# Raw tokens of two tiles placed by element-wise transfers, with split totals and a reordered attention tail

### What is the reference?

```python
h = jnp.concatenate([meta, x], axis=1)
n = _rms(h, norm_mix_w[l]);  z = n @ w_in[l]
q, k, v, glu, g_att, g_conv = jnp.split(z, splits, axis=-1)
...                                     # differential attention y_att, gated convolution y_conv
m = jax.nn.sigmoid(g_att) * y_att + jax.nn.sigmoid(g_conv) * y_conv
h = h + m @ w_out[l]                    # the raw h is first needed here
n2 = _rms(h, norm_ffn_w[l])
...                                     # convolved feed-forward, added to h
```

### What does the change do?

There are three parts. TensorE no longer turns tiles three and four of the raw tokens, and VectorE no longer copies them; sixteen transfers issued by ScalarE, one in each gated unit and one in each head, write `hT` element by element from memory, and VectorE waits for all of them before the residual. Two totals of squares are taken of a high and a low half of the sum instead of float32 values. In the second block's attention tail some operations of TensorE, ScalarE and VectorE stand in another order.

```diff
+        shl = at("shl", [128, 2, T], f32r, start=temp_start)
...
+            def total_split(use, ps, nn):
+                pe.wait_ge(s_sl2, use)
                 for a in range(2):
+                    o, c, w = cut(a, nn)
+                    for x in range(2):
+                        ins = mm(ps[:, a, o:o + w], ones[:], shl[:, x, c:c + w], start=(x == 0), stop=(x == 1))
+                ins.then_inc(s_sqf, 1)
...
-            for t in range(2, TT):
-                pe.wait_ge(s_xin[t], 16)
-                raw_tokens(t, psS[t - 2])
-            pe.wait_ge(s_hm, 3)
             project(ALLP[2], 1, 0, X, 0, HT, None)
...
-            pe.wait_ge(s_hm, 4)
             project(ALLP[3], 1, 1, X, 0, HT, None)
...
-                    total(1, psP[1], T3, 16)
+                    total_split(1, psP[1], T3)
...
-                    total(use, psS[1], nn, after)
+                    total_split(use, psS[1], nn)
...
             out_tokens(0, 0, (0, 1))
             turn(2, 8, 2, 3)
+            out_tokens(1, 0, (0, 1))
+            turn(2, 9, 3, 4)
             out_tokens(0, 0, (2, 3))
-            turn(2, 9, 3, 4)
-            out_tokens(1, 0, (0, 1))
             weighted(2, 9)
...
+            def sum_hi(after, n_):
+                act.wait_ge(s_sa, after)
+                fn(shl[:, 0, 0:n_], sacc[:, 0, 0:n_], ACT.Copy).then_inc(s_sh2, 1)
...
+            def late_tokens(j):
+                t, c = 2 + j // KT, j % KT
+                act.dma_start(hT[:, c, NM + 128 * t:NM + 128 * (t + 1)],
+                              A["x"][0][128 * t:128 * (t + 1), 128 * c:128 * (c + 1)].rearrange("q p -> p q"), allow_slow_non_contiguous=True).then_inc(s_lt, 16)
+
             for n in range(8):
                 glu_gate(n)
+                late_tokens(n)
...
                 hi(n + 1)
+                if h < NH:
+                    late_tokens(NH + h)
...
             attention_exps(2)
+            copy_probs(2, 6, 0, 1)
             output_hi(1)
-            copy_probs(2, 6, 0, 1)
+            copy_probs(2, 7, 1, 2)
+            copy_probs(2, 8, 2, 3)
             attention_exps(3)
-            copy_probs(2, 7, 1, 2)
+            copy_probs(2, 9, 3, 4)
             gelu(0)
-            copy_probs(2, 8, 2, 3)
             gelu(1)
...
+            def sum_lo(j, n_):
+                dve.wait_ge(s_sh2, j)
+                V.tensor_tensor(shl[:, 1, 0:n_], sacc[:, 0, 0:n_], shl[:, 0, 0:n_].bitcast(f32), ALU.subtract).then_inc(s_sl2, 1)
...
             lo(1)
-            for t in range(2, TT):
-                keep_tokens(t, psS[t - 2])
...
             clear_sums()
+            dve.wait_ge(s_lt, 16 * 2 * KT)
             for n in range(N_WO, N_WO + 4):
...
-            mask_logits(3)
             normalised_head(2, 2)
             normalised_head(2, 3)
+            mask_logits(3)
             output_lo(1)
-            for h in range(AT_H):
-                normalised_head(3, h)
+            invert_sums(3)
+            normalised(3)
```

More of the change, by code:

```diff
@@ L135, in program @@
         ident = sb("ident", [128, 128])
-        ones = sb("ones", [128, 128])
+        ones = sb("ones", [128, 128], f32r)
         vec = sb("vec", [128, V_ROWS + 8])
@@ L324, in program @@
         s_xt = sem("input_transposed")
+        s_lt = sem("late_tokens_loaded")
         s_hm = sem("input_copied")
@@ L330, in program @@
         s_sa = sem("squares_added")
+        s_sh2 = sem("sum_of_squares_hi")
+        s_sl2 = sem("sum_of_squares_lo")
         s_rt = sem("root_taken")
@@ L627, in _ @@
                                pattern=[[-1, 128]], channel_multiplier=1).then_inc(s_id, 1)
-            pool.memset(ones[:], 1.0).then_inc(s_id, 1)
+            pool.memset(ones[:].bitcast(f32), 1.0).then_inc(s_id, 1)
             pool.memset(eps6[:], 1e-6).then_inc(s_id, 1)
@@ L781, in total @@
                     o, c, w = cut(a, nn)
-                    ins = mm(ps[:, a, o:o + w], ones[:], sacc[:, which, c:c + w], start=True, stop=True)
+                    ins = mm(ps[:, a, o:o + w], ones[:].bitcast(f32), sacc[:, which, c:c + w], start=True, stop=True)
                 ins.then_inc(s_sqf, 1)
-            def accumulate(m, ps, nn, k):
-                pe.wait_ge(s_sq, m + 1)
+            def total_split(use, ps, nn):
+                pe.wait_ge(s_sl2, use)
                 for a in range(2):
-                    ins = mm(ps[:, a, 0:nn], ones[:], sq[:, m % 2, a * nn:(a + 1) * nn], start=(k == 0), stop=(k == KT - 1))
-                ins.then_inc(s_sa, 1)
+                    o, c, w = cut(a, nn)
+                    for x in range(2):
+                        ins = mm(ps[:, a, o:o + w], ones[:], shl[:, x, c:c + w], start=(x == 0), stop=(x == 1))
+                ins.then_inc(s_sqf, 1)
             pe.wait_ge(s_id, 3)
@@ L936, in convolution_means @@
                     o, c, w = cut(a, T3)
-                    ins = mm(psP[0][:, a, o:o + w], ones[:], nf[:, 1, c:c + w], start=True, stop=True)
+                    ins = mm(psP[0][:, a, o:o + w], ones[:].bitcast(f32), nf[:, 1, c:c + w], start=True, stop=True)
                 ins.then_inc(s_lm, 1)
@@ L1623, in _ @@
                 empty(h, 2)
+                if h == NH:
+                    sum_hi(16, T3)
                 if 0 <= a < NH:
@@ L1649, in _ @@
             hi(N_UP + 1)
+            sum_hi(24, T3)
             root(2, psS[1], T3, eps6)
@@ L1904, in _ @@
             attention_exps(2)
+            copy_probs(2, 6, 0, 1)
             output_hi(1)
-            copy_probs(2, 6, 0, 1)
+            copy_probs(2, 7, 1, 2)
+            copy_probs(2, 8, 2, 3)
             attention_exps(3)
-            copy_probs(2, 7, 1, 2)
+            copy_probs(2, 9, 3, 4)
             gelu(0)
-            copy_probs(2, 8, 2, 3)
             gelu(1)
+            copy_probs(3, 10, 0, 4)
+            output_hi(2)
+            gelu(2)
             lru_hi(0)
-            copy_probs(2, 9, 3, 4)
-            gelu(2)
             lru_hi(1)
-            copy_probs(3, 10, 0, 4)
+            hi(N_WO2 + 1)
             lru_hi(2)
-            output_hi(2)
-            hi(N_WO2 + 1)
             output_hi(3)
@@ L2231, in _ @@
                     add_square(8 + KT - 1, T3)
+                    sum_lo(1, T3)
                 taps(7 if h else 1)
@@ L2280, in _ @@
             lo(N_UP + 1)
+            sum_lo(2, T3)
             def ffn(n0, b, use, per, sums, start, width):
@@ L2520, in normalised @@
                 t = BLOCKS[i]
-                dve.wait_ge(s_pi, i + 1)
+                dve.wait_ge(s_pi, min(i, 2) + 1)
                 for h in range(AT_H):
@@ L2650, in _ @@
             lru_lo(1)
+            lo(N_WO2 + 1)
             lru_lo(2)
-            lo(N_WO2 + 1)
             output_lo(2)
```

### What did one profiled run look like?

The page is one execution under the profiler, slowest core; times in us unless marked ns, Lnnn a source line. Parts: engine busy times, 40 slices in busy tenths (PEclk is TensorE's granted clock), DMA queues, the critical chain, the costliest instruction groups (busy, mean ns, idle before and its releaser), DMA issues.

```text
span 1522.6 us, 25651 instructions
## 1 busy us (share of the span) xinstructions
PE 1504.5 (99%) x10060; PEld 1342.0 (88%) x10060; DVE 1122.1 (74%) x1677; ACT 647.3 (43%) x1005; POOL 42.2 (3%) x70
## 2 busy tenths in 40 slices
PE   8999999999999999999999999999999999999998
PEld 7999998998999999999988888888688888888887
DVE  5899999998665587777764458899848887877123
ACT  5324555555633334334334345754645433233122
POOL 0000111110000000000000020000000000000000
PEclk9999999999999999999999999999999999999999
DMA  6324222222233343332232443231132332332221
GB/s 181 84 83 111 56 65 75 68 73 57 63 104 84 84 111 83 88 105 83 67 94 79 115 111 87 57 84 43 56 111 62 105 110 83 101 92 101 106 83 56
DMA packets 235360, 131.65 MB, mean 86 GB/s; under 512 B 20984, under 2 KB 228740, under 8 KB 235284
## 3 DMA queue, kind: packets, MB, share of 16 engines
q1 hardware_dynamic: 234900, 130.40, 30.2%
q0 software_dynamic: 384, 0.20, 0.0%
HBM read 128.48 MB, written 2.10 MB: 86 GB/s over the span
## 4 chain that ended last, share of the span: by engine, by line
PE 89%; DVE 7%; ACT 3%; issue 1%; DMA 0%; SPq 0%; DVEq 0%; ACTq 0%
PE psP L702 31%; PE psS L702 25%; PE psP L768 8%; PE psS L1367 4%; PE psP L1367 4%; PE psP L725 4%; PE psP L1083 3%; DVE conv L2092 2%; PE psP L1249 1%; PE psS L1249 1%; DVE wl L1985 1%; PE psP L835 1%; PE psP L924 1%; PE psS L886 1%; ACT wh L1422 1%
## 5 line engine op out<-in xcount | busy, mean ns | idle before, releaser
L1985 DVE TENSOR_TENSOR wl<-raw,wh 128x2048 fp32r<-128x2048 f32 x124 | 284.1, 2291 | 173.4 <-ACT wh L1422 171.9
L1422 ACT ACTIVATE wh<-raw 128x2048 fp32r<-128x2048 f32 x124 | 237.0, 1911 | 212.8 <-PE psS L1367 74.3
L702 PE MATMUL psP<-xh,wh 128*128 128x264 f32 (+3 forms) x1184 | 295.5, 312 | 1.3 <-ACT u L1524 0.5
L702 PE MATMUL psP<-xl,wh 128*128 128x264 f32 (+3 forms) x1184 | 291.3, 309 | 0.0
L702 PE MATMUL psP<-xh,wl 128*128 128x264 f32 (+3 forms) x1184 | 290.7, 308 | 0.0
L702 PE MATMUL psS<-xh,wh 128*128 128x256 f32 (+3 forms) x880 | 210.1, 305 | 0.4 <-DVE hT L2014 0.4
L702 PE MATMUL psS<-xl,wh 128*128 128x256 f32 (+3 forms) x880 | 208.0, 303 | 0.0
L702 PEld LDWEIGHTS psP<-xh,wh 128*128 128x128 f32 x1184 | 192.2, 189 | 17.6 <-issue 4.2
L702 PE MATMUL psS<-xh,wl 128*128 128x256 f32 (+3 forms) x880 | 207.5, 302 | 0.0
L702 PEld LDWEIGHTS psP<-xl,wh 128*128 128x128 f32 x1184 | 192.6, 189 | 12.1 <-issue 0.2
L702 PEld LDWEIGHTS psP<-xh,wl 128*128 128x128 f32 x1184 | 192.3, 189 | 11.8
(11 more groups left out here) (463 smaller groups left out, 2390.6 us busy)
## 6 DMA issues: line engine op xcount, KB each, us to landing
raw<-in_w_in_dram SPq DMA_DIRECT2D x74, 512.0 KB, 4.9
raw<-in_w_up_dram SPq DMA_DIRECT2D x44, 512.0 KB, 4.8
raw<-in_ffn_up_dram SPq DMA_DIRECT2D x44, 512.0 KB, 4.5
raw<-in_ffn_down_dram SPq DMA_DIRECT2D x22, 512.0 KB, 4.0
raw<-in_w_out_dram SPq DMA_DIRECT2D x16, 512.0 KB, 4.4
raw<-in_w_down_dram SPq DMA_DIRECT2D x16, 384.0 KB, 3.7
raw<-in_w_down_dram SPq DMA_DIRECT2D x16, 320.0 KB, 4.0
raw<-in_w_conv_out_dram SPq DMA_DIRECT2D x8, 512.0 KB, 4.6
```

The costliest lines, as they stand in the source:

```text
L702: ins = mm(ps[0:rows, a, o:o + w], W[:, s, half, k, 0:rows], Y[:, k, c0 + c:c0 + c + w], start=(k == 0 and p == 0), stop=(k == KT - 1 and ...
L1422: fn(wh[:, n % 2], raw[:, n % 2], ACT.Copy).then_inc(s_hi, 1)
L1985: V.tensor_tensor(wl[:, n % 2], raw[:, n % 2], wh[:, n % 2].bitcast(f32), ALU.subtract).then_inc(s_lo, 1)
```

### How fast was the old version?

| what | value |
|---|---|
| median of 3 runs | 1525.22 us (1524.87 to 1525.32) |
| profiled execution | 1524.37 us, its span 1522.6 us |
| PE busy | 1504.5 us, 99% of the span |
| DVE busy | 1122.1 us, 74% |
| ACT busy | 647.3 us, 43% |
| transfers | 131.65 MB in 235,360 packets |
| chain of waits | PE 89%, DVE 7%, ACT 3%, issue 1% |

### What did the forecast say?

The prediction took TensorE, busy 99% of the span, to bound the kernel. Gains of 1.7 us at the start and 1.5 us in the tail, 3.2 us together with transfers costing nothing, gave likeliest 1522.0 us, range 1517.5 to 1530.

### Did it help?

The changed kernel took 1601.34 us (median of 4 runs, 1599.16 to 1602.86) against 1525.05 us: a ratio of 1.05, 95% interval 1.0488 to 1.0512, slower by 76 us. The prediction was 1522.0 us.

A forecast was written before the change was run, and what follows sets the result against it.

The forecast's parts named there:

- They are first needed at 478.35 us, so they fit: Before the residual: the element-wise transfers, 280 us in all, would be done by 478.35 us, when their data is first needed.
- the transfers' price: On the transfer engines: 262,144 elements moved, 280 us in all, adding nothing to the forecast time.
- estimate of 18 us a transfer: Each element-wise transfer: 1,024 pieces on one of sixteen engines at 17 ns a piece, so 18 us.
- The slower side: At 31 ns an element transfers need 510 us, weight loads queue or ScalarE stalls, residual waits: some 1,590 us; slower, chance 0.23.
- Room beside the weight loads: On the transfer engines: weight loads of 4 to 5 us have room beside the element-wise transfers.
- The start: Kernel start: sixteen transposes of tiles three and four go; of 2.46 us about 1.7 us is won, limited by low-half weights.
- The tail and the totals: Second mixer's tail: output products fill TensorE's 2.2 us wait for turned probabilities, gaining 1.5 us; split totals count nothing.
- forecast sum of gains: Whole kernel: 1.7 us at the start and 1.5 us in the second mixer's tail, together 3.2 us.

### Why was the prediction wrong?

The main cause: ScalarE's instruction queue was held at the issue of an element-wise transfer until the one ahead was nearly worked off. Such transfers follow each other every 21.5 us, while a gated unit without the hold lasts 11.7 us. The eight units took 173.9 us in place of 91.3 us, 82.6 us more. ScalarE makes the high half of each unit's weights, so its hold stops VectorE and then TensorE. Idle time behind an issue came to 119.8 us ahead of the taps and 16.1 us at the first head; the slack of about 8.6 us that ScalarE had in a unit took up part of these 135.9 us, and the rest is the loss. With fifteen of the transfers at least 23 us apart and the sixteenth sent as whole rows, the kernel took 1520.11 us, 0.3% faster than before. With the same bytes sent as whole rows at the same places (the turning left out) it took 1520.32 us in one run.

On TensorE the loss has two parts. Against the kernel with the transfers spread out, which has the same 10,044 TensorE instructions, the span of the changed kernel is 1600.3 - 1519.0 = 81.3 us longer. Of these, 67.0 us are idle time (83.2 against 16.2 us), which fits its waits for late weights and for the first head's eviction in this stretch, 67.3 us together. The other 14.3 us are longer busy time (1517.1 against 1502.8 us): the granted clock was 0.82 of full speed between 31 and 205 us, against 1.00 in the units with the transfers spread out, and the same matmuls took longer.

- **The step that failed** is "They are first needed at 478.35 us, so they fit", by which the transfers' price was put at nothing. It compared all transfers with a far deadline, and never one transfer with the time between two issues. Its own estimate of 18 us a transfer already exceeded the unit of 11.7 us. What the runs showed in its place is the hold of ScalarE at the issues, 82.6 us. The estimate was also a little small: 21.5 us for 1,024 pieces on each of sixteen engines is 21 ns a piece, not 17 ns. No run had transfers at 17 ns a piece; by the prediction's own 18 us they too would outlast the unit.
- **The slower side** was told as some 1,590 us, close to the 1601.34 us measured, with a stall of ScalarE among its reasons. That the number is close is luck, as its condition was wrong: it wanted 31 ns a piece, and its sum was a wait at the residual for the last transfer. The hold came at 21 ns, and no wait at the residual appeared; the last transfer was issued at 408.8 us and the residual began at 559.1 us.
- **Room beside the weight loads**, which the prediction took for granted, held in time, not in speed. With transfers spread out the loads landed after 9.5 us in place of 4.4 us, and TensorE had no new wait of over 0.5 us in the units.
- **The start**, forecast as a gain of 1.7 us for the sixteen transposes that go, was right in size once the hold was away. The stretch between the first projection's last weight load and the next projection, which the transposes filled, was 2.46 us; with the transfers spread out it is 0.73 us, ended by the low half of the weights as forecast. The times agree: with the transposes kept and everything else changed the kernel took 1521.71 us, with the spread transfers in their place 1520.11 us, 1.6 us less. The timeline of TensorE's weight loads there:

```profile
30.23 0.31 PEld L841 LDWEIGHTS psP<-xh,wl 128*128 128x128 f32 x2
31.27 0.30 PEld L706 LDWEIGHTS psS<-xh,wh 128*128 128x128 f32 x2 [0.73 <-DVE wl L2007]
```

- **The tail and the totals**, the reordered attention tail and the sums of squares taken of two halves, were forecast at 1.5 us and nothing and came to 2.9 us: with everything but the transfers the kernel took 1521.71 us against 1524.64 us. In the changed kernel's trace 2.6 us of the gain lie between the first feed-forward's residual and the second block's (352.7 us against 355.3 us), where the tail is. TensorE's wait for the turned probabilities, 2.2 us before, is gone from the waits of that stretch, where 0.6 us remain for another reason.

So the forecast sum of gains, 3.2 us, was under the 4.5 us that the spread transfers gave (1524.64 - 1520.11), and the price, counted as nothing, was 82.6 us.

The Trainium skill ("DMA: Bandwidth & Descriptors", Rules for kernel authors) says that a strided last dimension becomes one descriptor for each element. The trace agrees: 262,400 packets for 262,144 elements. The Trainium skill ("Perfetto Trace Analysis", What "DMA-bound" means) reads the issuing engine's transfer slices as descriptor generation rather than data movement. Here that reading needs care: the 128-row transfer's slice of 18.30 us was spent behind another transfer, since 128 rows with no elements ahead of them were issued in at most 0.40 us.

### What carries over to other kernels?

Before a compute engine issues a transfer of many small pieces, compare the time that one transfer needs with the time to the next issue on that engine, and not only the total with the deadline. If the pieces take longer, every later instruction of that engine waits, and an engine with 41% busy time becomes the one that sets the pace. In the trace, look for idle time put down to "issue" and for long slices of the issuing queue; spacing the issues can turn the loss into the gain that was looked for.

### What did the runs show of the hardware?

An issue behind a finished transfer took 0.33 to 0.44 us, for 128 rows as for 16,384 elements; behind an unfinished one it took up to 21.2 us. It need not wait for the landing: with the transfers spread out, issues 23.4 us apart (103.08 and 126.43 us) took 0.37 and 0.41 us, while a transfer landed 25.5 us after its issue (median). The elements used 9.0% of the sixteen engines' span, 0.09 x 16 x 1600.3 us / 262,400 = 8.8 ns a piece, while they were worked off at 21 ns a piece, so the engines were not full; what set the slower pace wasn't tried.

With TensorE waiting in each unit its granted clock fell to 0.82 of full speed between 31 and 205 us, a mix of its two levels of 1.2 and 2.4 GHz. The 96 matmuls of a unit, which take 11.7 us undisturbed, took 14.2 us there from 64.57 us, after a wait of 8.32 us; two of them took 0.64 us at first and 0.41 us later:

```profile
69.14 0.64 PE L706 MATMUL psS<-xl,wh 128*128 128x264 f32 x2
69.58 0.45 PE L706 MATMUL psS<-xh,wl 128*128 128x264 f32 x2
69.87 0.41 PE L706 MATMUL psS<-xh,wh 128*128 128x264 f32 x2
```

With the transfers spread out the clock stayed at full speed in the units (1.00 between 30.78 and 122 us).
